# Hymba step on one core: the setup stage is dissolved into retention, cached rows are split four and four

## The diff under test

The setup stage is taken out. In retention, head 0, each x tile is squared and scaled on ScalarE, its rsqrt is made on GpSimd, TensorE turns it half by half into one new PSUM bank, and VectorE copies it to `g.hT` with the gain multiplied in. Tiles 0 to 7 (and the sample, at place 2) are loaded on SyncE's queue, later ones on ScalarE's. Six of the eight weight chunks of head 0 are loaded on ScalarE's queue too, and all eight are split as at the other heads' borders. The sample's z is made in eight groups of 512 columns, whose weights come through the ring of the cached rows; the group of the attention query comes first, and its norm and rotary are done in slots 2 and 3. The other groups are stored as they are; their rotary and key norm move to the output stage. The cached rows are four in retention (ring of 6, was 7) and four in attention (ring of 4, was 3).

```diff
-def setup_stage(nc, io, g):
...
-RET_PLAN = [(spread(0, [2, 3, 3, 2, 3, 3]), 5, spread(10, RET_VALUES))] + [
-    (spread(end - 11, [2, 1, 2, 2, 2, 1, 1, 1, 1, 1, 0, 2]), end, spread(end + 5, RET_VALUES))
-    for end in (17, 29, 41, 53)]
+RET_PLAN = [
+    (spread(4, [2, 1, 1, 2, 1, 1, 2, 1, 1, 2, 1, 1]), 15, spread(20, [1] * 8)),
+    (spread(17, [2, 1, 1, 2, 1, 1, 2, 1, 1, 2, 1, 1]), 28, spread(33, [1, 1, 1, 1, 1, 1, 2])),
+    (spread(29, [2, 1, 1, 2, 1, 1, 2, 1, 1, 2, 1, 1]), 40, spread(45, [1, 1, 1, 1, 1, 1, 2])),
+    (spread(41, [2, 1, 1, 2, 1, 1, 2, 1, 1, 2, 1, 1]), 52, spread(57, [1, 1, 1, 1, 1, 1, 2])),
+]
+RET_GROUPS = [
+    (4, spread(0, [2, 2])), (0, spread(16, [1, 1, 1, 1])), (1, spread(28, [2, 2])), (2, spread(31, [2, 2])),
+    (3, spread(40, [2, 2])), (5, spread(43, [2, 2])), (6, spread(52, [2, 2])), (7, spread(55, [2, 2])),
+]
 DIFF_PLAN = [
-    (spread(0, [2, 2, 1, 2, 1, 2, 1, 2, 1, 2]), 9, spread(14, [1, 0, 1, 1, 1, 1, 1, 1, 1])),
-    (spread(23, [2, 1, 2, 1, 2, 1, 2, 1, 0, 1, 2, 1]), 34, spread(39, [1] * 8)),
-    (spread(48, [1, 2, 1, 2, 1, 2, 1, 2, 1, 2, 1]), 58, spread(63, [1, 1, 2, 2, 1, 1])),
+    (spread(0, [2, 1, 2, 1, 2, 1, 2, 1, 1, 2, 1]), 10, spread(15, [1, 1, 1, 1, 1, 1, 1, 1])),
+    (spread(12, [2, 1, 1, 1, 1, 1, 1, 1, 1, 2, 2, 2]), 24, spread(29, [1, 1, 1, 1, 1, 1, 1, 1])),
+    (spread(27, [1, 1, 1, 1, 1, 2, 2, 2, 1, 2, 1, 1]), 39, spread(44, [1, 1, 1, 1, 1, 1, 1, 1])),
+    (spread(42, [1, 1, 1, 1, 1, 1, 2, 2, 2, 2, 1, 1]), 54, spread(59, [1, 1, 1, 1, 1, 2, 1])),
 ]
-DIFF_ROWS = Rows(5, 3, DIFF_PLAN, SLOTS)
+DIFF_ROWS = Rows(4, 4, DIFF_PLAN, SLOTS, [])
-RET_ROWS = Rows(0, 7, RET_PLAN, RET_SLOTS)
+RET_ROWS = Rows(0, 6, RET_PLAN, RET_SLOTS, RET_GROUPS)
...
+def row_weights_pe(pe, g, R, s):
+    for n, i in R.weights.get(s, []):
...
+        out = R.group_bank[n]
+        for x in range(2):
+            c = 2 * i + x
+            for j in range(COLS):
+                last = pe.matmul(out[CW * j:CW * j + NS, 0:P], g.hsT[:, c, :], slot[:, x, j * P:(j + 1) * P],
+                                 start=(c == 0), stop=(c == DC - 1))
+        last.then_inc(R.weights_used, 1)
...
 # retention_stage, SyncE: ahead of the slots
+            load_x(0)
+            sp.dma_start(g.ident[:], io["c_ident"]).then_inc(ident_loaded, 16)
+            for c in range(2):
+                sp.dma_start(w_raw[c][:].rearrange("p (g x) -> p g x", g=4), w_src[c, :, 0:3 * NH + 1:NH, :]
+                             ).then_inc(w_loaded[c], 16)
...
+            sp.wait_ge(zq_ready, 1)
+            store_group(sp, io, zq, R, 0)
+            sp.wait_ge(pages_loaded, 16)
+            sp.wait_ge(R.z_stored, 16 * COLS)
...
 # retention_stage, ScalarE: ahead of the slots
+            square_x(0)
+            for c in range(2, DC):
+                load_weights(0, c)
+            scale_x(0)
+            square_x(1)
+            for c in range(2):
+                split_w(0, c)
+            for n in range(2):
+                split_h(n)
+            for c in range(2, DC):
+                split_w(0, c)
+            square_x(2)
             for s in range(TABLES - 1):
                 load_table(s)
-            for n in range(2):
-                split_h(n)
+            scale_x(1)
+            scale_x(2)
+            square_x(3)
...
 # retention_stage, VectorE: the copy of a turned half
+                    dve.tensor_tensor(half_of_h(g, 2 * tile_of(n) + half),
+                                      bank["x"][:].rearrange("p (c x) -> p c x", c=4),
+                                      bc(norm_gT[:, 4 * half:4 * half + 4].unsqueeze(2), [P, 4, P]), ALU.mult
+                                      ).then_inc(x_kept, 1)
...
 # retention_stage, VectorE: in slot s
+                if s == 0:
+                    keep_x(1, 0)
+                    keep_x(1, 1)
+                    keep_x(X_SAMPLE, 0)
+                if s + 3 < X_TILES:
+                    keep_x(s + 3, 0)
...
                     split_h(2 * s + 2)
                     split_h(2 * s + 3)
+                if s + 3 < X_TILES:
+                    keep_x(s + 3, 1)
...
 # retention_stage, TensorE: in slot s
                 if s < TILES:
                     products(s, range(0, 2))
+                if s == 0:
+                    turn_x(1, 0)
+                elif s + 3 < X_TILES:
+                    turn_x(s + 3, 0)
                 if is_block(c):
                     turn(c)
                 if s < TILES:
                     products(s, range(2, 4))
+                if s == 0:
+                    turn_x(1, 1)
                 if is_block(c):
                     inner(c)
                 if s < TILES:
                     products(s, range(4, 6))
+                if s == 0:
+                    turn_x(X_SAMPLE, 0)
+                    pe.wait_ge(bank_zeroed, 1)
+                elif s + 3 < X_TILES:
+                    turn_x(s + 3, 1)
...
+                row_weights_pe(pe, g, R, s - 1)
                 row_values_pe(pe, R, s - 1)
...
                 if s < TILES:
                     products(s, range(6, 8))
+                if s == 0:
+                    turn_x(3, 0)
+                    turn_x(3, 1)
+                    pe.wait_ge(x_kept, X_TURN[X_SAMPLE, 0] + 1)
...
 # final_stage: sample steps
-AT_QUERY = 2
-AT_STATES = 6
+AT_KEYS = 2
+AT_QUERY = 5
+AT_STATES = 8
...
+                if q == AT_KEYS - 1:
+                    dve.wait_ge(loaded, 96)
+                    square_keys()
+                if q == AT_KEYS:
+                    rotate_qk()
+                if q == AT_KEYS + 3:
+                    norm_keys()
```

More of the change, by code:

```diff
@@ L520, with __init__ @@
 class Rows:
-    def __init__(self, first, depth, plan, slots):
+    def __init__(self, first, depth, plan, slots, groups):
         self.first, self.depth, self.count = first, depth, len(plan)
+        self.groups = [grp for grp, _ in groups]
+        self.weights = {}
+        for n, (_, at) in enumerate(groups):
+            for i in range(DC // 2):
+                self.weights.setdefault(at[i], []).append((n, i))
+        self.group_ends = [at[-1] for _, at in groups]
+        self.weights_from = groups[1][1][0] if groups else None
         self.ends = [end for _, end, _ in plan]
@@ L534, in __init__ @@
         for s in range(slots):
+            self.order += [("w", n, i) for n, i in self.weights.get(s, [])]
             self.order += [("k", r, j) for r, j in self.keys.get(s, [])]
@@ L539, in __init__ @@
         self.at = {e: n for n, e in enumerate(self.order)}
-        assert len(self.order) == 2 * NPAIR * self.count
+        assert len(self.order) == 2 * NPAIR * self.count + DC // 2 * len(groups)
     def tensors(self, nc, ctx, tag):
@@ L567, in wait_loaded, with ring_free @@
         eng.wait_ge(self.ring_loaded[self.at[e] % self.depth], 32 * (self.at[e] // self.depth + 1))
+def ring_free(sp, R, n):
+    if n >= R.depth:
+        before, rb, jb = R.order[n - R.depth]
+        if before == "k":
+            sp.wait_ge(R.keys_used, NPAIR * rb + jb + 1)
+        elif before == "v":
+            sp.wait_ge(R.values_used, NPAIR // 2 * rb + jb // 2 + 1)
+        else:
+            sp.wait_ge(R.weights_used, DC // 2 * rb + jb + 1)
 def row_load(sp, io, g, R, n):
     kind, r, j = R.order[n]
+    if kind == "w":
+        ring_free(sp, R, n)
+        at = 512 * R.groups[r]
+        for i in range(2):
+            c = 2 * j + i
+            sp.dma_start(R.ring[n % R.depth][:, i, :], io["w_in"][0, c * P:(c + 1) * P, at:at + 512]
+                         ).then_inc(R.ring_loaded[n % R.depth], 16)
+        return
     if kind == "k" and j == 0:
@@ L651, in row_steps_pe @@
             pe.wait_ge(R.row_dve, d + 1)
+            if r == 0 and R.groups:
+                pe.wait_ge(R.z_taken, 1)
             pe.transpose(R.row_bank[0:HC, 0:P], R.row_max[:], g.ident[:]).then_inc(R.row_pe, 1)
@@ L684, in row_values_pe, with store_group @@
         last.then_inc(R.values_used, 1)
+def row_weights_pe(pe, g, R, s):
+    for n, i in R.weights.get(s, []):
+        if i == 0:
+            if n >= 1:
+                pe.wait_ge(R.z_taken, n)
+        R.wait_loaded(pe, ("w", n, i))
+        slot = R.slot(("w", n, i))
+        out = R.group_bank[n]
[5 more added lines that the diff above has]
+        last.then_inc(R.weights_used, 1)
+def store_group(sp, io, z, R, n):
+    for j in range(COLS):
+        at = 512 * R.groups[n] + j * P
+        sp.dma_start(io["z_sample"][:, at:at + P], z[CW * j:CW * j + NS, :]).then_inc(R.z_stored, 16)
 def row_store(pool, io, R, s):
@@ L774, with x_of, tile_of @@
 TABLES = 4
-RET_ROWS = Rows(0, 7, RET_PLAN, RET_SLOTS)
+RET_ROWS = Rows(0, 6, RET_PLAN, RET_SLOTS, RET_GROUPS)
+XRING = 4
+X_EARLY = 8
+X_TILES = NT + 1
+X_SAMPLE = 2
+X_BATCHES = [(0, 0), (1, 1), (2, 2), (3, 3), (4, 4)] + [(n, n + 1) for n in range(5, X_TILES, 2)]
+X_BATCH = {n: b for b, (lo, hi) in enumerate(X_BATCHES) for n in range(lo, hi + 1)}
```

(226 more changed lines are left out.)

403 lines of the change are left out of this document (100 added, 303 removed).

## The computation

```python
def project(h, w_in, pos, g_q, g_k):
    z = jnp.einsum('bld,de->ble', h, w_in)          # d = 1024, e = 4096: eight groups of 512
    rq, rk, rv, rg, dq, dk, dv, dg = jnp.split(z, offs, axis=-1)
    rq = rope(rq...); rk = rope(rk...) * (DK_RET ** -0.5)
    dq = rope(rms_norm(dq..., g_q), pos, ROPE_THETA, ROT_DIFF)
    dk = rope(rms_norm(dk..., g_k), pos, ROPE_THETA, ROT_DIFF)
    return rq, rk, rv, rg, dq, dk, dv, dg

hp = rms_norm(yp, norm_g)                            # prompt, 2048 x 1024
rq, rk, rv, rg, dq, dk, dv, dg = project(hp, w_in, pos_p, q_norm_g, k_norm_g)
o_ret, S_p = retention_prompt(rq, rk, rv)            # chunks of 128, state carried on
o_diff = diff_prompt(dq, dk, dv, lam)
yp = merge(yp, o_ret, o_diff, rg, dg, ...)           # norm, gate, y = x + u @ w_out
hs = rms_norm(ys, norm_g)                            # sample, 8 x 1024
... = project(hs, w_in, pos_s, q_norm_g, k_norm_g)
o_ret, S_s = retention_chunk(state_ret, rq, rk, rv)
o_diff = diff_attend(dq, pos_s, k_all, k_pos_s, v_all, lam)   # k_all: pages of the cache, and dk
```

## Where the time went without the edit

| | us |
|---|---|
| median of 3 runs | 1779.09 |
| lowest, highest | 1778.38, 1781.48 |
| the profiled execution, its time | 1777.7 |
| its span in the profile | 1775.9 |
| TensorE matmul (PE) busy | 1591.1 (90%) |
| VectorE (DVE) busy | 1012.5 (57%) |
| GpSimd (POOL) busy | 1009.8 (57%) |
| ScalarE (ACT) busy | 647.3 (36%) |
| DMA traffic | 324.88 MB, mean 183 GB/s |

### Its profile

The page is one execution under the profiler, slowest core; times in us unless marked ns, Lnnn a source line. Parts: engine busy times, 40 slices in busy tenths (PEclk is TensorE's granted clock), DMA queues, the critical chain, the costliest instruction groups (busy, mean ns, idle before and its releaser), DMA issues. The chain is left out here.

```text
span 1775.9 us, 28357 instructions
## 1 busy us (share of the span) xinstructions
PE 1591.1 (90%) x8308; PEld 1184.5 (67%) x8308; DVE 1012.5 (57%) x1819; ACT 647.3 (36%) x1819; POOL 1009.8 (57%) x1927
## 2 busy tenths in 40 slices
PE   5868899999989996899999999999998997599999
PEld 1236666666666764677777778777786775476886
DVE  2459877568487533666645667445667664235421
ACT  2232232232232231355554566545553465210100
POOL 4649868668486435885538777565688564200000
PEclk9989999999999998999999999999999998799999
DMA  8665677776767656573447443375346415344341
GB/s 293 230 202 185 212 237 247 259 247 226 260 201 249 212 172 220 197 236 104 152 155 244 164 156 130 137 243 173 119 163 216 144 37 174 98 154 145 122 136 61
DMA packets 188058, 324.88 MB, mean 183 GB/s; under 512 B 17441, under 2 KB 84138, under 8 KB 179698
## 3 DMA queue, kind: packets, MB, share of 16 engines
q1 hardware_dynamic: 137970, 205.55, 36.1%
q10 hardware_dynamic: 46864, 109.10, 17.7%
q0 software_dynamic: 3072, 8.43, 1.2%
HBM read 278.48 MB, written 44.53 MB: 182 GB/s over the span
## 5 line engine op out<-in xcount | busy, mean ns | idle before, releaser
L598 POOL TENSOR_TENSOR s_ring<-s_ring,s_q_row 128x1024 f32<-128x1024 f32 x128 | 306.2, 2406 | 109.7 <-DMA s_ring<-in_cache_k 59.8
L1640 PE MATMUL s_z<-g_w_hi,g_h_tile 128*128 128x512 f32 x512 | 222.1, 434 | 23.3 <-PEq L780 10.3
L1104 PE MATMUL s_z<-g_w_hi,s_h_hi 128*128 128x512 f32 x512 | 221.9, 433 | 21.5 <-DVE s_h_lo L1003 10.9
L1389 ACT ACTIVATE s_p<-s_sc,s_neg_max 128x1024 f32<-128x1024 f32 (+4 forms) x192 | 167.7, 877 | 128.9 <-DVE s_neg_max L1564 101.0
L1106 PE MATMUL s_z<-g_w_hi,s_h_lo 128*128 128x512 f32 x512 | 204.9, 400 | 0.0
L1642 PE MATMUL s_z<-g_w_hi,g_h_tile 128*128 128x512 f32 x512 | 203.8, 398 | 0.0
L1105 PE MATMUL s_z<-g_w_lo,s_h_hi 128*128 128x512 f32 x512 | 203.3, 397 | 0.0
L1641 PE MATMUL s_z<-g_w_lo,g_h_tile 128*128 128x512 f32 x512 | 202.4, 395 | 0.0
L1689 PE MATMUL s_o<-s_v,s_aT 128*128 128x128 f32 x1088 | 156.6, 285 | 4.7 <-ACT s_aT L1370 4.5
L605 DVE TENSOR_REDUCE s_scores<-s_ring 128x16 f32<-128x1024 f32 x128 | 151.3, 1210 | 10.5 <-POOL s_ring L598 9.9
L1689 PEld LDWEIGHTS s_o<-s_v,s_aT 128*128 128x128 f32 x1088 | 142.6, 199 | 10.3 <-ACT s_aT L1370 7.1
(11 more groups left out here) (239 smaller groups left out, 3353.2 us busy)
## 6 DMA issues: line engine op xcount, KB each, us to landing
s_ring<-in_cache_k SPq DMA_DIRECT2D x256, 256.0 KB, 3.5
s_ring<-in_cache_v SPq DMA_DIRECT2D x256, 256.0 KB, 3.4
g_h_tile<-h_split_scratch ACTq DMA_DIRECT2D x64, 1024.0 KB, 5.5
w_raw<-in_w_in SPq DMA_DIRECT2D x8, 2048.0 KB, 10.0
x_in<-in_x_prompt SPq DMA_DIRECT2D x16, 512.0 KB, 6.3
s_table<-c_rope_ret ACTq DMA_DIRECT2D x64, 128.0 KB, 3.9
s_w_raw<-in_w_in ACTq DMA_DIRECT2D x32, 256.0 KB, 4.1
u_scratch<-s_gate POOLq DMA_DIRECT2D x32, 256.0 KB, 4.0
```

Source lines behind the costliest of these rows:

```text
L598: pool.tensor_tensor(slot[:], slot[:], bc(R.q_row[:].unsqueeze(1), [P, 2, 512]), ALU.mult).then_inc(R.keys_times_q, 1)
L1104: pe.matmul(b[:], hi[:, c, :], g.w_hi[:, wc, :], start=(wc == 0), stop=False)
L1389: act.activation(dst, score_bank[e % 2][:, 0:w], ACT.Exp, bias=neg_max[a % 2][:, m:m + 1], scale=-1.0, accum_out=sums[a % 2][:, m, u:u + 1 ...
L1640: pe.matmul(z_bank[:], hi, g.w_hi[:, c, :], start=(c == 0), stop=False)
```

## Forecast, written ahead of the run

TensorE was taken as the limit inside retention and as mostly busy in attention. Terms -101 + 12 + 16 + 28 - 9 + 14 + 2 = -38 took 1779 to 1741 us; idle slots filled made it 1735, between 1695 and 1765.

## On the chip

Change in run time: +8.5%.

| | before | after |
|---|---|---|
| median, us | 1778.82 (4 runs) | 1932.82 (4 runs, 1926.6 to 1933.73) |
| ratio to before | | 1.0855, 95% interval 1.083 to 1.088 |
| the profiled execution's span, us | 1775.9 | 1931.2 |
| first product of retention | 123.2 | 21.6 |
| first product of attention | 685.5 | 645.1 |

The kernel became 8.55% slower. The setup stage is gone as planned, which saves 101.6 us; retention grows by 61.2 us; attention, where only the cached rows' plan and ring changed, grows by 195.0 us.

The account below looks back on a forecast made before the run.

Parts of the forecast that it names:

- The setup stage goes and the first product comes at 22 us: minus 101 us: Start of kernel: retention's first product comes at about 22 us instead of 123.22, removing 101 us.
- Slot 0 waits for x and weights, plus 12, and the turns of x add 16 in head 0: Retention, head 0: waits for weights, x tiles and sample through one bank cost 12 us; turns of x add about 16.
- The eight groups of the sample's z cost 28 us, a cached row less gives 9 back: Retention: z groups cost 2 to 6 us each, together 28; one cached row leaving gives minus 9.
- the 19 of the sum: Retention: the share of the summed terms made of plus 28 for the z groups and minus 9 for the cached row.
- The fourth row in attention costs plus 9 for TensorE and plus 5 "for the tighter order": Attention: the cached row moved in from retention adds 9 us, and the tighter order 5 us.
- the price of 14: Attention: the fourth cached row's total in the sum, plus 9 and plus 5 us.
- The last stage: plus 2: Output stage: a few small VectorE steps ahead of the query add 2 us.
- The way to the other side: Slower, about 1791 us: VectorE holds head 0's slots (48), groups cost 40, attention loses 20 to its fourth row; chance 0.06.

## Afterwards

### Why the prediction was wrong

It forecast 1735 us, between 1695 and 1765, faster; the kernel took 1932.82 us, 8.55% slower. The main cause is the plan of cached rows in attention together with its ring of four places. The places are buffers; each takes one load, a pair of pages of keys or of values, and SyncE fills them in a fixed order from one queue. In 24 slots the plan lays one or two key pairs of one row beside two value pairs of the row before, three or four loads for four places. In most of these slots a value load then needs the place of a key pair of the slot before, or stands in the queue behind a key load that needs it. VectorE reduces that key pair only in the middle of the slot in which TensorE wants the values, and TensorE, itself in order, stands until they have landed. Attention grew from 864.2 to 1059.2 us, and these 24 slots from 338.7 to 517.3. With eight places and nothing else changed in plan or work the kernel took 1748.45 us; with the new attention plan alone in the old kernel it took 1944.42 us (one run). Whether fewer than eight places would do, or an earlier reduction of the keys, was not run.

Point by point:

- **The setup stage goes and the first product comes at 22 us: minus 101 us.** Right. The first product came at 21.6 us instead of 123.2, minus 101.6.
- **Slot 0 waits for x and weights, plus 12, and the turns of x add 16 in head 0.** About right in sum. The 16 slots of head 0 went from 129.0 to 161.4 us, plus 32 against 28.
- **The eight groups of the sample's z cost 28 us, a cached row less gives 9 back.** The groups were cheaper, their 512 records kept TensorE busy for 18.1 us (16.0 and 2.1 by bank). But the rest of retention grew from 433.3 to 462.1 us, 28.8 against the 19 of the sum. In retention, too, TensorE waits for cached values now, 23.4 us in 12 waits, where it had none before. The weights of the groups go through the same ring, which has six places instead of seven. The kernel before, run with four rows of its old plan, seven places and no groups in retention, has no such wait either; its retention takes 545.7 us instead of 562.3, so the row less was worth 16.6 there and not 9 (one run). No run separates the plan, the groups and the missing place.
- **The fourth row in attention costs plus 9 for TensorE and plus 5 "for the tighter order".** This is the step that failed. The fourth row was priced as work, and as work the price of 14 was near: with eight places, four rows take 19.4 us more of attention than the old three. The wait for its loads was not priced at all. The forecast counted TensorE's busy time, and put 5 us, for which it gave no reason from the rows, on the order of the slots; the order in four places cost 175.6 us, 195.0 less the 19.4. What was needed stood in the plans: the number of loads in a slot against the places of the ring, and which engine gives a place back, at which point of its slot.
- **The last stage: plus 2.** 226.2 to 226.9 us.
- **The way to the other side.** A slower end was put at 1791 us, with 20 us for the fourth row. It named VectorE's order in head 0 and the row, but as load on engines, not as a wait for a place.

The loss of 178.6 us in the 24 slots has three main parts. TensorE stood 96.2 us in 18 waits for values, where it had none before. It stood 38.1 us, 32.1 more than before, waiting for GpSimd to split the next head's weights at the borders. Those weights are loaded by the same in-order queue, behind the blocked rows; ScalarE, which takes them first, waited 55.1 us for them, and with eight places 4.6 us, and TensorE's wait for the split fell to 2.6 us. The third part is busy time: TensorE is busy 379.8 us in these slots and was 327.9 before, 52.0 us more. With eight places the same matmuls are busy 340.2 us there, so some 12 us are work and some 40 go with a lower clock. No run changed the clock alone. The 24 slots in three stretches, with four places and then with eight (us; busy us of TensorE, its weight loads, VectorE, ScalarE, GpSimd, with instructions; clock, DMA share, GB/s):

```profile
796.20:962.20 166.00, 119.13 (x663) 89.70 (x663) 71.88 (x130) 63.53 (x174) 82.45 (x166) 0.85 0.42 145
1037.60:1211.80 174.20, 129.91 (x727) 98.13 (x725) 84.56 (x142) 69.61 (x186) 86.96 (x160) 0.87 0.41 142
1294.10:1471.30 177.20, 130.80 (x711) 97.93 (x709) 84.92 (x143) 70.05 (x186) 89.33 (x169) 0.85 0.42 142
```

```profile
797.50:906.80 109.30, 107.77 (x662) 83.18 (x661) 68.38 (x124) 62.33 (x168) 78.26 (x156) 1.00 0.58 196
981.20:1100.10 118.90, 116.84 (x727) 91.63 (x725) 78.90 (x136) 69.29 (x185) 90.50 (x160) 1.00 0.56 194
1178.10:1295.80 117.70, 115.54 (x710) 90.23 (x709) 80.17 (x139) 67.63 (x179) 91.36 (x165) 1.00 0.60 200
```

The clock follows the waits. Two stretches of the kernel after, six microseconds each, around a wait of 3.13 us that ends at 881.68 (columns as above):

```profile
876.00:882.00 6.00, 2.87 (x26) 2.31 (x28) 2.58 (x6) 4.34 (x13) 4.53 (x19) 1.00 0.88 334
882.00:888.00 6.00, 6.00 (x24) 4.26 (x17) 1.60 (x3) 0.00 (x0) 0.81 (x1) 0.72 0.12 47
```

TensorE is busy less than half of the first stretch at full clock, and busy throughout the second at a granted 0.72, a mix of 1.2 and 2.4 GHz. The Trainium skill, in "TensorE: Matmul & The Clock Gate", section "What's actually happening", says that "the default state is throttled, and activity releases the throttle"; the trace agrees, with matmuls of 512 columns 0.43 us apart just after the wait (883.78, 884.21) and 0.23 us apart at 887.11 and 887.34. The two rows show the loads as well: a DMA share of 0.88 while TensorE stands and of 0.12 while it works, where the whole stage has 0.44. On average the loads were not too many for the DMA engines; they came late and then together, beside a 1 MB tile of h on ScalarE's queue. The Trainium skill, in "Trainium Kernel Development and Optimization", section "Best Practices", asks for double-buffering so that DMA overlaps with compute; four places for three or four loads a slot are a buffer for one slot, and eight, which are two, took the wait for values from 100.1 to 4.1 us.

With eight places the kernel comes near what was forecast, 1748.45 us (1743.99 to 1755.23) where the terms sum to 1741, but not by every term. In its profiled run, the slowest of four, retention grew by 60.6 us where the terms (12, 16, 28 and minus 9) sum to 47, and attention by 17.8 where they had 14.

### What to carry to other kernels

Before work is moved into a shared ring, count for every step the loads against the places, and ask who gives a place back and when: if that is a step on another engine in the very slot that needs the load, the transfer is on the critical path, however small its work. An average load (half-busy engines, DMA share 0.49) doesn't show it. A wait in an in-order queue also holds what stands behind it, here the next head's weights, and TensorE pays again in clock: 46.8 us on 4613 unchanged matmuls.

### What the runs showed of the hardware

A group of the sample's z is 64 records of eight weight columns and 128 columns of data, spread over four column groups of the array. It cost TensorE about 2.3 us (18.1 us for eight groups), 35 ns a record, although the records last 273 to 283 ns on average in the profile. They overlap: around 200 us of the kernel after, the four records of the four column groups start 7 ns apart, and the next four some 90 to 110 ns after them.

The time of a load went with what another queue moved. Of the four 256 KB pages of values held back together at 872.40 us, two landed 2.7 and 2.8 us after their issue. The other two, issued after ScalarE's queue had started a 1 MB tile of h at 874.02 us, took 5.5 and 6.5 us. Over the 24 slots the median was 4.8 us for the 66 pages whose way to SBUF overlapped with that of such a tile, and 2.9 us for the 18 others. No run moved the tile's load, so this is what goes together and not a proven cause.
